# Two buffers for the sample retention states of a fused decoder layer

## What was changed

A second state buffer (stateT) is placed over constants that the phase no longer reads, and states alternate between the two. States 0 and 1 are loaded at the phase's first chunk; state k + 2 is loaded 9 chunks after the chunk at which state k was scaled, and waits for the query's matmuls and the store of state k. Scale, update and output of state k come at chunks 115 + 7 k, 116 + 7 k and 118 + 7 k (before: 115, 117 and 118 + 7 k); the load of the sample's value row gets its own function and follows the store. The clearing of the PSUM bank moves back to the end of the phase ahead. The last work of the cache attention (own_values and the steps behind it) moves 8 chunks later in YR. The table STARTS holds the numbers 24 + 16 m, which the formula gave before.

```diff
-FIRST, LAP = 24, 16
+FIRST = 24
+STARTS = (24, 40, 56, 72, 88, 104, 120, 136)
...
-STATE0, STATE_LAP = 112, 7
-SCALE_AT, NEW_AT, OUT_AT = 3, 5, 6
+STATE0, STATE_LAP = 115, 7
+SCALE_AT, NEW_AT, OUT_AT = 0, 1, 3
...
+        stateT = place("stateT", [P, H_R, 2, 256], F32, at=(made["cst"][0] + where["mask"][0] * 4 + 31) // 32 * 32)
+        assert after("stateT") <= after("cst")
+        states = (stateS, stateT)
...
+                    if it == 1 and j == 31:
+                        pe.wait_ge(S["r_s_sb"], 4)
+                        pe.wait_ge(S["r_std"], 2)
+                        zero_bank(2)
...
-                if j == 1:
+                sample_step(phYR.number(0, j))
+                if j == 9:
                     own_values()
...
             def state_scale(k):
-                act.wait_ge(S["st_in"], k * 16 + 16)
+                act.wait_ge(st_in[k % 2], k // 2 * 16 + 16)
...
             def load_state(k):
-                pool.wait_ge(S["st_ps"], k + 1)
-                pool.wait_ge(S["st_stored"], k * 16 + 32)
-                pool.dma_start(stateS[:, :, :, :].rearrange("p h d e -> p (h d) e"),
-                               a["state_ret"][k:k + 1].rearrange("o h (d p) e -> p (o h d) e", p=P)).then_inc(S["st_in"], 16)
+                if k >= 2:
+                    pool.wait_ge(S["st_ps"], k)
+                    pool.wait_ge(st_stored[k % 2], k // 2 * 16)
+                pool.dma_start(states[k % 2][:, :, :, :].rearrange("p h d e -> p (h d) e"),
+                               a["state_ret"][k:k + 1].rearrange("o h (d p) e -> p (o h d) e", p=P)).then_inc(st_in[k % 2], 16)
+
+            def load_state_value(k):
+                if k:
+                    pool.wait_ge(S["st_new"], k)
                 pool.dma_start(vbc[:, :, :].rearrange("p h e -> p (h e)"), v_rows[k:k + 1, :].partition_broadcast(P)).then_inc(S["vb_in"], 16)
...
-            for c in range(FIRST, phYR.chunk0):
+            for c in range(FIRST, phYF.chunk0):
...
-                if c == STATE0:
+                if c == phG.chunk0:
                     pool.wait_ge(S["r_store_v"], 32)
                     pool.wait_ge(S["r_store_s"], 32)
                     pool.wait_ge(S["r_lo"], 4)
-                k = state_due(c, 0)
-                if k is not None:
-                    load_state(k)
-                k = state_due(c, NEW_AT)
+                    load_state(0)
+                    load_state_value(0)
+                    pool.wait_ge(S["multiplied"], phG.chunk0 + RING + 1)
+                    load_state(1)
+                k = state_due(c, OUT_AT)
                 if k is not None:
                     store_state(k)
+                    if k + 1 < DEC:
+                        load_state_value(k + 1)
+                k = state_due(c, STATE_LAP + 2)
+                if k is not None and k + 2 < DEC:
+                    load_state(k + 2)
```

More of the change, by code:

```diff
@@ L60, with due @@
 VALUE_AT = (27, 31, 35, 39)
-STATE0, STATE_LAP = 112, 7
-SCALE_AT, NEW_AT, OUT_AT = 3, 5, 6
+STATE0, STATE_LAP = 115, 7
+SCALE_AT, NEW_AT, OUT_AT = 0, 1, 3
 LAST_STATE = STATE0 + 7 * STATE_LAP + OUT_AT
-def due(c, at, first=FIRST, lap=LAP):
-    m, rest = divmod(c - first - at, lap)
-    return m if rest == 0 and 0 <= m < 8 else None
+def due(c, at):
+    return STARTS.index(c - at) if c - at in STARTS else None
 def state_due(c, at):
-    return due(c, at, STATE0, STATE_LAP)
+    k, rest = divmod(c - STATE0 - at, STATE_LAP)
+    return k if rest == 0 and 0 <= k < 8 else None
 def shape_constants(SEQ, DEC, PAST, H_R):
@@ L321, in layer_kernel @@
         raw_in = [sem(f"raw_in{i}") for i in range(RING)]
+        st_in = [sem(f"st_in{i}") for i in range(2)]
+        st_stored = [sem(f"st_stored{i}") for i in range(2)]
         x_in = [sem(f"x_in{i}") for i in range(5)]
@@ L331, in layer_kernel @@
           r_s_sb r_mean_ps r_cen r_sq r_var_ps r_std r_y r_hi r_lo r_store_s r_store_v q_in page_used sc_made
-          mx_ps dg_made mb_ps sm_made ex_made es_made es_ps probT_made pv_ps ov_made ov_ps st_in vb_in st_scaled
-          st_new st_ps oe_made or_ps orS_made st_stored t_of t_mean_ps t_cen t_sq
-          t_var_ps t_std t_or t_hi t_lo mix_made mix_hi_made mix_lo_made u_made lnm_ps cen_made sq_made
+          mx_ps dg_made mb_ps sm_made ex_made es_made es_ps probT_made pv_ps ov_made vb_in st_scaled
+          st_new st_ps oe_made own_ps orS_made lf_stored t_of t_cen t_sq
+          t_std t_or t_hi t_lo mix_made mix_hi_made mix_lo_made u_made lnm_ps cen_made sq_made
           lnv_ps lnstd_made x1_made x1_hi_made x1_lo_made r_res g_made g_hi_made g_lo_made scaled x1_act_made
@@ L393, in layer_kernel @@
         phLast = Phase(plan, 1, down_chunks(1, 3 * 512))
-        assert phKV.chunk0 == 16 and phR.chunk0 == 48 and phG.chunk0 == STATE0 and phYR.chunk0 == 176
+        assert phKV.chunk0 == 16 and phR.chunk0 == 48 and phG.chunk0 == 112 and phYR.chunk0 == 176
         dm0 = where["dmask"][0]
@@ L675, in own_values @@
                     last = tr(X[:, 0, t * P:(t + 1) * P], ovE[:, t * P:(t + 1) * P], ident)
-                last.then_inc(S["ov_ps"], 1)
+                last.then_inc(S["own_ps"], 1)
             def sample_step(c):
@@ L824, in state_out @@
                     for i in range(H_R):
-                        last = mm(X[i * 32:i * 32 + DEC, 2, 0:256], qZ[:, i, d, 1:DEC + 1], stateS[:, i, d, :],
+                        last = mm(X[i * 32:i * 32 + DEC, 2, 0:256], qZ[:, i, d, 1:DEC + 1], states[k % 2][:, i, d, :],
                                   start=False, stop=False, skip_group_check=True)
@@ L832, in own_rows, with sample_sum @@
                     last = tr(X[:, 1, e * P:(e + 1) * P], ovE[:, e * P:(e + 1) * P], ident)
-                last.then_inc(S["or_ps"], 1)
-            def sample_sum(src, bank, signal):
+                last.then_inc(S["own_ps"], 1)
+            def sample_sum(src, bank):
                 for e in range(2):
                     last = mm(X[:, bank, 0:32], const("ones"), src[:, :, e, :], start=e == 0, stop=e == 1)
-                last.then_inc(S[signal], 1)
+                last.then_inc(S["own_ps"], 1)
             for it in range(phG.iters):
@@ L843, in _ @@
                     multiply(phG, it, j)
[L844 to L847, removed]
                     k = state_due(c, OUT_AT)
@@ L854, in _ @@
                         pe.wait_ge(S["orS_made"], 1)
-                        sample_sum(orS, 2, "t_mean_ps")
+                        sample_sum(orS, 2)
                     if c == LAST_STATE + 4:
                         pe.wait_ge(S["t_sq"], 1)
-                        sample_sum(small[:, 1, :].rearrange("p (h e b) -> p h e b", h=H_R, e=2), 1, "t_var_ps")
+                        sample_sum(small[:, 1, :].rearrange("p (h e b) -> p h e b", h=H_R, e=2), 1)
                     sample_step(c)
@@ L1097, in state_scale @@
             def state_scale(k):
-                act.wait_ge(S["st_in"], k * 16 + 16)
+                act.wait_ge(st_in[k % 2], k // 2 * 16 + 16)
                 for i in range(H_R):
-                    last = A(stateS[:, i, :, :].rearrange("p d e -> p (d e)"), stateS[:, i, :, :].rearrange("p d e -> p (d e)"),
-                             ACT.Copy, scale=gammas[i])
+                    st = states[k % 2][:, i, :, :].rearrange("p d e -> p (d e)")
+                    last = A(st, st, ACT.Copy, scale=gammas[i])
                 last.then_inc(S["st_scaled"], 1)
@@ L1123, in _ @@
                     if c == LAST_STATE + 5:
-                        act.wait_ge(S["t_var_ps"], 1)
+                        act.wait_ge(S["own_ps"], 3)
                         A(small[:, 2, 0:32], X[:, 1, 0:32], ACT.Sqrt, bias=eps_gn, scale=1.0 / 256.0).then_inc(S["t_std"], 1)
@@ L1131, in _ @@
                 split_hi(act, phYR, 0, j + AHEAD)
-                if j == 3:
+                sample_step(phYR.number(0, j))
+                if j == 11:
                     act.wait_ge(S["t_of"], 1)
                     A(ofT_hi[:, :, SEQ:T], small[:, 0, :].rearrange("p (h b) -> p h b", h=H_F), ACT.Copy).then_inc(S["t_hi"], 1)
-            act.wait_ge(S["st_stored"], 32 + 16 * DEC)
+            act.wait_ge(st_stored[0], 16 * DEC // 2)
+            act.wait_ge(st_stored[1], 16 * DEC // 2)
             with act.Fori(0, phYF.iters) as it:
@@ L1491, in state_new @@
                     for d in range(2):
-                        last = V.scalar_tensor_tensor(out=stateS[:, i, d, :], in0=vbc[:, i, :], scalar=rk1[:, i, d, :],
-                                                      in1=stateS[:, i, d, :], op0=ALU.mult, op1=ALU.add)
+                        st = states[k % 2][:, i, d, :]
+                        last = V.scalar_tensor_tensor(out=st, in0=vbc[:, i, :], scalar=rk1[:, i, d, :], in1=st, op0=ALU.mult, op1=ALU.add)
                 last.then_inc(S["st_new"], 1)
@@ L1519, in _ @@
                     if c == LAST_STATE + 2:
-                        dve.wait_ge(S["or_ps"], 1)
+                        dve.wait_ge(S["own_ps"], 1)
```

(21 more changed lines are left out.)

## The computation

```python
def retention_chunk(q, k, v, state, log_g):              # for a sample token, l = 1
    ...
    o = o + jnp.einsum('bihd,bhde->bihe', q, state) * cross[None, :, :, None]
    new_state = jnp.exp(log_g * l)[None, :, None, None] * state + jnp.einsum('bjhd,bjhe->bhde', k * kdec[None, :, :, None], v)
    return o, new_state

def trunk_layer(h, p, pos, attend, w_in, ...):
    rq, rk, rv, rg, fq, fk, fv, logf, gr, gf = branch_inputs(h, w_in, b_f, pos)   # h @ w_in
    o_r, s_new, o_f = attend(rq, rk, rv, fq, fk, fv, logf)
    ...
    y_r = o_r.reshape(b, l, W_R).astype(h.dtype) @ w_ret_proj
    y_f = o_f.reshape(b, l, W_F).astype(h.dtype) @ w_fox_proj
    mix = (jax.nn.sigmoid(gr) * y_r + jax.nn.sigmoid(gf) * y_f) @ w_out
    ...                                                    # LayerNorm, SwiGLU, gate, LayerNorm
```

## The kernel as it stood

| | us |
|---|---|
| median of 3 runs | 1870.82 (1869.94 to 1878.73) |
| the profiled execution | 1869.65, span 1868.0 |
| TensorE matmuls busy | 1769.2 (95% of the span) |
| VectorE busy | 1021.5 (55%) |
| ScalarE busy | 783.6 (42%) |
| GpSimd busy | 117.8 (6%) |
| data moved | 386.41 MB, mean 207 GB/s |

### One profiled run, no edit

How to read it: one execution, slowest core, us unless ns; L and a number is a source line. 1 busy time by engine, 2 the same in 40 slices (tenths; PEclk the granted TensorE clock), 3 DMA queues, 4 the chain that set the end, 5 groups by cost and what they waited for, 6 DMA issues and landing times.

```text
span 1868.0 us, 37781 instructions
## 1 busy us (share of the span) xinstructions
PE 1769.2 (95%) x14270; PEld 1710.0 (92%) x14270; DVE 1021.5 (55%) x2119; ACT 783.6 (42%) x918; POOL 117.8 (6%) x198
## 2 busy tenths in 40 slices
PE   6999999999877799999879999999999999999996
PEld 5999989899767798999879999999999999999995
DVE  6457675875665545575655544444444444444544
ACT  5444434334343344343354455555433344444333
POOL 3001011111212110000000000000000000000000
PEclk9999999999888999999999999999999999999998
DMA  7558597887989997556425655555555655555551
GB/s 209 154 181 293 183 324 259 284 305 239 323 301 332 314 309 236 170 180 184 148 83 173 192 180 179 179 179 180 172 176 185 186 180 180 179 178 171 175 175 47
DMA packets 316594, 386.41 MB, mean 207 GB/s; under 512 B 14384, under 2 KB 291376, under 8 KB 316360
## 3 DMA queue, kind: packets, MB, share of 16 engines
q1 hardware_dynamic: 289760, 289.14, 49.7%
q0 software_dynamic: 26384, 95.83, 14.1%
q10 hardware_dynamic: 352, 0.12, 0.0%
HBM read 371.21 MB, written 13.84 MB: 206 GB/s over the span
## 4 chain that ended last, share of the span: by engine, by line
PE 80%; DMA 7%; DVE 6%; ACT 3%; issue 3%; POOLq 1%; POOL 0%; ACTq 0%; DVEq 0%; SPq 0%
PE acc L538 24%; PE acc L543 24%; PE acc L539 24%; DMA stateS<-in_state_ret 3%; DMA out_ret_state_sample<-stateS 2%; DMA page<-in_cache_v 1%; DVE pagesum L1318 1%; DVE stateS L1492 1%; PE X L886 1%; DVE wlo L472 1%; ACT whi L467 1%; PE X L667 1%; DMA raw<-in_w_in 1%; ACT stateS L1100 1%; DVE uT L1622 0%
## 5 line engine op out<-in xcount | busy, mean ns | idle before, releaser
L472 DVE TENSOR_TENSOR wlo<-raw,whi 128x1024 fp32r<-128x1024 f32 (+1 forms) x552 | 658.4, 1201 | 678.5 <-ACT whi L467 672.1
L467 ACT ACTIVATE whi<-raw 128x1024 fp32r<-128x1024 f32 (+1 forms) x552 | 568.3, 1038 | 666.3 <-PE acc L543 640.4
L538 PE MATMUL acc<-x_hi,whi 128*128 128x264 f32 x1664 | 415.5, 285 | 10.6 <-DVE x_lo L1631 6.8
L539 PE MATMUL acc<-x_lo,whi 128*128 128x264 f32 x1664 | 414.9, 285 | 0.0
L538 PE MATMUL acc<-hT_hi,whi 128*128 128x264 f32 x1408 | 367.8, 295 | 0.1
L539 PE MATMUL acc<-hT_lo,whi 128*128 128x264 f32 x1408 | 359.2, 290 | 0.0
L538 PEld LDWEIGHTS acc<-x_hi,whi 128*128 128x128 f32 x1664 | 313.6, 188 | 11.6 <-issue 7.2
L539 PEld LDWEIGHTS acc<-x_lo,whi 128*128 128x128 f32 x1664 | 315.0, 189 | 0.0
L538 PEld LDWEIGHTS acc<-hT_hi,whi 128*128 128x128 f32 x1408 | 272.0, 193 | 10.1 <-issue 8.3
L539 PEld LDWEIGHTS acc<-hT_lo,whi 128*128 128x128 f32 x1408 | 273.3, 194 | 0.6 <-issue 0.5
L543 PE MATMUL acc<-x_hi,wlo 128*128 128x264 f32 x1664 | 238.9, 286 | 0.0
(11 more groups left out here) (329 smaller groups left out, 1545.0 us busy)
## 6 DMA issues: line engine op xcount, KB each, us to landing
raw<-in_w SPq DMA_DIRECT2D x256, 512.0 KB, 3.7
raw<-in_w_in SPq DMA_DIRECT2D x176, 512.0 KB, 6.5
page<-in_cache_k POOLq DMA_DIRECT2D x64, 512.0 KB, 5.3
page<-in_cache_v POOLq DMA_DIRECT2D x64, 512.0 KB, 7.0
raw<-in_w_out SPq DMA_DIRECT2D x32, 512.0 KB, 4.3
raw<-in_w_pg SPq DMA_DIRECT2D x32, 512.0 KB, 3.6
stateS<-in_state_ret POOLq DMA_DIRECT2D x8, 1024.0 KB, 9.2
out_ret_state_sample<-stateS POOLq DMA_DIRECT2D x8, 1024.0 KB, 8.4
```

Source lines behind the costliest of these rows:

```text
L467: nc.scalar.activation(whi[:, s, 0:k, :], raw[:, s, 0:k, :], ACT.Copy).then_inc(S["hi_made"], 1)
L472: nc.vector.tensor_tensor(wlo[:, s, 0:k, :], raw[:, s, 0:k, :], whi[:, s, 0:k, :].bitcast(F32), ALU.subtract).then_inc(S["lo_made"], 1)
L538: mm(acc[c.acc][:, m, 0:T], w, xh[:, c.kt0 + t, :], start=c.first and t == 0, stop=False)
L539: mm(acc[c.acc][:, m, 0:T], w, xl[:, c.kt0 + t, :], start=False, stop=False)
```

## A guess before measuring

Full DMA engines were to decide, gaining 17 us over seven laps, ahead of TensorE's pace (30 us); with later, lighter laps gaining more, the gain was put at 21 us: 1850 us, range 1836 to 1863.

## On the chip

The kernel now needs 0.67% less time.

The changed kernel takes 1858.20 us (median of 5 runs, 1853.59 to 1863.22) against 1870.58 us (median of 5, 1869.3 to 1878.73): a ratio of 0.9933 with a 95% interval of 0.9913 to 0.9953. That is 12.4 us less.

What follows compares the result with a forecast made beforehand.

Steps and rivals of the forecast that it cites:

- The mechanism: Gate phase: one state buffer chains store (10.26 us), load (9.32 us) and scaling; TensorE waits, and the change removes the store.
- The bound by full DMA engines: Gate phase: engines already 97% busy at 343 GB/s in a good stretch limit seven laps to a 17 us gain.
- the price of a lap of 7 chunks: Gate phase: about 9.4 MB per lap at 343 GB/s takes 27.4 us, against 29.8 us before.
- the lighter laps would gain more: Later laps of the gate phase gain more than the others; the whole gain was put at 21 us.
- TensorE's own bound: From 480 to 710 us, some 1,600 matmuls at 8.0 per us take 200 us, a gain of 30 us.
- The way to the other side: Gate phase: early state loads delay chunks and TensorE's clock drops more, ending near 1880 us; slower by over 0.5%: chance 0.04.
- The small points: Gate phase: first state still late, spacing table changes nothing, later own_values should stay off the path; no sizes given.

## Looking back

### Why the prediction was right, and its gain too large

The forecast was 1850 us (1836 to 1863), a gain of 21 us; measured were 1858.2 us, a gain of 12.4 us. The direction and the range held; the size of the gain was put too high by about two thirds.

**The mechanism was right.** The prediction said that the one state buffer makes store, load and scaling follow one another, and that TensorE waits for them. In the chain of waits before, a store of 8 to 10 us and a load of 7 to 11 us did stand one behind the other, and TensorE stood 37.3 us in front of the state matmuls; after the change it was 5.4 us. Main cause of the measured outcome: the second buffer takes the store out of the path and gives the load a lead. With one buffer again, and the store at the chunk of the update as in the kernel before, all other edits kept, the kernel took 1874.55 us, a ratio of 1.0012 (0.9999 to 1.0025) to the kernel before; with the second buffer the ratio is 0.9933 (0.9913 to 0.9953). The fall in the state wait by itself is no measure of the gain: with the buffer undone it was already down to 17.8 us, and the kernel was no faster.

**The bound by full DMA engines was right, its size was not.** The step that failed is the price of a lap of 7 chunks, 9.4 MB at 343 GB/s or 27.4 us, which gave 17 us for seven laps. Above all the bytes were too few. With both traces cut at the same matmuls, the heavy part (chunks 120 to 152: weights, key and value pages and states) moved 46.51 MB after the change, 10.2 MB per 7 chunks. The transfers issued there say what was missed: 32 weight chunks, 31 pages, and 5 value rows and 2 query rows that count 512 KB each, besides the states. At 0.52 MB for 512 KB, seven chunks, seven pages and a state in and out make 9.4 MB, and the rows add some 0.75 MB. (With the eight to ten pages that the prediction named, its list would have come to some 10 to 11 MB and not to 9.4.) At 343 GB/s 10.2 MB take 29.7 us, which is nearly the whole lap of 29.8 us that was to be shortened. The rate was the smaller error: 333 GB/s over the heavy part after the change, 324 before. At the 2.4 us a lap that the sum gave, the heavy part, 4.6 laps long, should have gained 11 us, more than the 8.6 us by which the forecast gain was too high. It gained nothing in this pair of traces: 139.5 us before, 139.9 us after, or some 30.5 us per 7 chunks in both. From the first store to the last, seven laps, the gain was 7.6 us in place of 17.

The DMA engines were already busy for 0.92 to 0.93 of the heavy part before; after, for 0.92 to 0.98. What TensorE no longer waited for states it waited for weights and pages: ScalarE's wait for weight chunks rose from 15.2 to 79.1 us, and the median time from issue to landing of a chunk between 480 and 720 us from 7.8 to 11.8 us. The gain came from chunks 152 to 168, where the key pages are over: 70.0 to 61.6 us, with TensorE busy for 60.7 of them and some 7.6 MB per 7 chunks. There it is TensorE, and no longer the DMA engines, that sets the pace. That the lighter laps would gain more was said and held. The split is that of one trace each, and the trace after is of the slowest execution: with the state loads issued two chunks sooner, in a kernel that took 1854.09 us, the heavy part took 135.9 us.

The Trainium skill, in "DMA: Bandwidth & Descriptors", section "Issuing engines are not separate DMA queues", says that requests issued by different engines run on the same 16 DMA engines and interleave. The trace agrees: weight chunks issued by SyncE took 11.8 us in place of 7.8 us to land when GpSimd's state requests moved.

**That it is the bytes that hold the phase now** is shown by two runs. Without 12 of the 16 state transfers the changed kernel took 1834.86 us, 23 us less; without six stores alone, which nothing waits for, it took 1842.11 us, 16 us less. In the latter the heavy part moved 41.21 MB at 336 GB/s in 122.6 us, where the changed kernel moved 46.51 MB at 333 GB/s in 139.9 us: fewer bytes at the same rate. Bunching of the requests is left as a smaller matter: with those sooner loads the interval of the ratio (0.9879 to 0.9933) overlaps that of the change, and with the states moved in quarters, a chunk apart, the kernel took 1861.66 us. Neither run isolates it.

**TensorE's own bound** (8.0 to 8.7 matmuls per us, some 30 us to gain) fits: without the state traffic it did 8.25 per us, and the kernel was 36 us faster than before.

**The way to the other side**, early state loads crowding out weights and pages while TensorE's clock drops more often, came true in part. The crowding took back the whole gain in the heavy laps, but made them no slower than by 0.4 us in sum. The clock did not drop more often: the mean granted clock of the two halves of the heavy part was 0.90 and 0.90 before, 0.90 and 0.94 after.

**The small points held.** The first state was still late (TensorE waited 5.0 us for it). The spacing table holds the same chunk numbers. What the later own_values costs was not measured alone: with the buffer undone, all other edits together come to a ratio of 1.0012.

### What to carry to other kernels

Before pricing a second buffer, add up every transfer of a lap from the list of DMA issues, rows that are spread over the partitions included, and set the time that these bytes need against the time that the lap takes. In the heavy laps here the two were alike (10.2 MB at the 343 GB/s of a good stretch need 29.7 us, and a lap took 30.5 us before), and taking a wait away only turned it into a wait for the next transfer; the gain was in the laps that had fewer bytes. Cut both traces at the same work to see which laps gained. And with a single buffer, the place of the store in the issuing engine's order is on the path: in this kernel it was best right at the update.

### What the runs showed of the hardware that was not expected

With one buffer, the store's place in GpSimd's in-order stream of requests was worth 13 us: two chunks behind the update 1887.98 us, one chunk 1883.26 us, none 1874.55 us.

In stretches of 10 us the DMA engines moved up to 387 GB/s after the change (600 to 610 us, share 1.03), while the heavy stretches of some 70 us (chunks 120 to 136 and 136 to 152) averaged 320 and 346 GB/s, and 334 and 357 GB/s with the state loads issued two chunks sooner. The page "HBM Reference" of the Trainium skill (section "Specifications (TRN2)") gives about 358 GB/s as a core's share with both cores of a pair streaming, and more for a core alone. A single core ran here, and the 387 GB/s agree with that.

The small value rows are no small transfer: the row of 4 KB that is spread over 128 partitions for each state counts as 512 KB in the list of DMA issues, and between 480 and 720 us of the changed kernel it took a median of 13.5 us to land.
